# The row of norm factors as two F32R products instead of one F32 product, and none for the last attention stage

## The chip, the cores and the metric

One core of a Trainium2 chip runs the kernel; seven others are not used. The metric is the device time of one execution in microseconds, the median of several runs.

## The reference

Two transformer blocks of two layers each are applied to x, 256 tokens by 1024 features, in float32. The first block has four mixers side by side in each layer (neighbourhood, differential, dilated and latent attention), an output projection and a gated feed forward of width 2816; then a norm. The second block has a feed forward, stick-breaking attention, two feed forwards, sliding-window attention and a last feed forward. Each of the ten stages begins with the same norm:

```python
def rms_norm(x, g):
    xf = x.astype(jnp.float32)
    y = xf * lax.rsqrt(jnp.mean(xf * xf, axis=-1, keepdims=True) + EPS)
    return (y * g.astype(jnp.float32)).astype(x.dtype)
...
        h = rms_norm(x, ffn_norm[l])
        x = x + (jax.nn.silu(h @ w_gate[l]) * (h @ w_up[l])) @ w_down[l]
```

## The kernel before

The ten stages follow each other as h0, hf0, h1, hf1, hf2, hsb, hf3, hf4, hsw, hf5: "h" is an attention stage (layer 0, layer 1, stick-breaking, sliding window), "hf" a feed forward. The names are those of the `Turned` objects; a class object holds a stage's sums of squares, mean and factor r.

Precision: a float32 matrix is used as an upper part in F32R (w_hi, written by ScalarE) and a lower part, the rest (w_lo, one tensor_tensor of VectorE that reads raw and w_hi, lines 1592, 1602 and 1606, here called a split). A product is then three F32R products, or two where one of them is 512 wide (lines 663 to 665, 766, 767). Weights come in tiles of 2048 columns through three slots, loaded by SyncE's queue.

The norm is not applied to x. TensorE transposes x, the products are made from the unscaled values, and the factor of each token is multiplied in afterwards. Where a result has the tokens in its partitions, the factor is a column r (128x2, one column for each of the two token tiles). Where a result is transposed, tokens along the free axis, the factor is needed as a row of 256 values in every partition:

- ScalarE sums the squares of x (line 1232); GpSimd adds them, forms the mean and the power -0.5 (`norm`, `rstd_of`, lines 2192 to 2221), which gives r.
- GpSimd multiplies the 128x128 identity by each column of r and by -1 and writes the two halves of row_diag (line 2226, two tensor_scalars of 128x128, F32).
- TensorE multiplies a matrix whose elements are all -1 (`ones`) by row_diag into PSUM bank 7 (`row_sums`, line 691, an F32 product with 256 columns). With the two signs each partition then holds the row r.
- VectorE copies it to `row` (line 1620) and uses it by lines 1669 and 1694.

Each engine runs its program in the order written. `row_sums` is called behind the first half of the second gate tile in a feed forward (behind the whole of it in hf2), after the first transposed group in h0 and h1, and after the first half of the second group in hsb. hsw needs no row and calls no row_sums, but GpSimd makes its diagonals there too. In h0 and h1, bank 7 is next used by `latent_up` (line 980), which waits until VectorE has copied the row. In hf2 the norm factor of two norms is combined, so its r has a longer chain (lines 2203 to 2218).

GpSimd goes on with its own work behind the diagonals: scale_of in a feed forward (line 2231), the latent factors and rotations in h0 and h1 (2194, 2197, 2264 to 2291), the head factors in hsw (2336 to 2346), which end in line 2346, whose result VectorE needs for the keys (line 2110).

In hsb VectorE makes F32R copies of two constant matrices ahead of the first head pair, later_r and ones_r (lines 2024 and 2025), both parts of the tile `logs`. `logs` has 2048 columns, the last 256 of them unused.

Of the kernel before, what the change touches and what calls it, by code (L numbers as in the profile page):

```python
# [7 lines left out]
F32 = mybir.dt.float32  # L8
F32R = mybir.dt.float32r
I32 = mybir.dt.int32  # L10
ALU = mybir.AluOpType
# [3 lines left out]
P = 128  # L15
D = 1024
S = 256
NT = S // P
# [142 lines left out]
def program(nc, i, out):  # L161
    ctx = ExitStack()
    with ctx:
        def sb(name, shape, dt=F32):
            return ctx.enter_context(nc.sbuf_tensor(name, shape, dt))
# [3 lines left out]
        def signal(name, by=1):  # L169
            signals.append(Signal(ctx.enter_context(nc.semaphore(name)), by))  # L170
            return signals[-1]
# [11 lines left out]
        logs = sb("logs", [P, 2048], F32R)  # L183
        const = sb("const", [P, CW])
# [3 lines left out]
        small = sb("small", [P, 1600])  # L188
        junk = sb("junk", [P, 512])
        row = sb("row", [P, S])  # L190
        row_diag = sb("row_diag", [P, S])
        ffT = sb("ffT", [P, 4, 2 * S], F32R)
        pos_i = sb("pos_i", [P, NT], I32)
        ps = ctx.enter_context(nc.psum_tensor("ps", [P, 8, 512], F32))
# [5 lines left out]
        ident = const[:, C_IDENT:C_IDENT + P]  # L200
        ones = const[:, C_ONES:C_ONES + P]
# [3 lines left out]
        def cols(n):  # L205
            a = taken[0]
            taken[0] += n
            assert taken[0] <= 1600
            return small[:, a:a + n]

        def gain(base, c):
# [4 lines left out]
        d_ident, d_x, d_const, d_gains = (signal(n, 16) for n in ("d_ident", "d_x", "d_const", "d_gains"))  # L216
# [8 lines left out]
        turned, used, product, p_row, p_gains, p_t5 = (  # L225
            signal(n) for n in ("p_turned", "p_used", "p_product", "p_row", "p_gains", "p_t5"))
# [19 lines left out]

        scaled, heads_scaled, sunk, rotated_sw = (signal(n) for n in ("g_scaled", "g_heads_scaled", "g_sunk", "g_rotated_sw"))
        keys_scaled, final_gained = signal("v_keys_scaled"), signal("g_final_gain")
        halves, rstd, row_diagged, up_scaled, g_na, keys_copied, rotated_g, diff_g, mixed_g = (
            signal(n) for n in ("g_half", "g_rstd", "g_row_diag", "g_up_scale", "g_na", "g_keys", "g_rotated", "g_diff",  # L250
                                "g_mixed"))
# [105 lines left out]
        lat_r = {l: cols(4) for l in range(2)}  # L357
        diff_ss, diff_mean, diff_r = ({l: cols(NT * H) for l in range(2)} for _ in range(3))
        head_ss, head_mean, neg_r = (cols(2 * 18).rearrange("p (t h) -> p t h", t=NT) for _ in range(3))
        sw_r2, sw_r8, rope_sin = cols(2), cols(2), cols(2 * 16)  # L360
        sw_stats = cols(4 * 12).rearrange("p (b n) -> p b n", b=4)
        stats = cols(4 * 14).rearrange("p (g n) -> p g n", g=4)
# [21 lines left out]
        diff_normed = work[:, 3840:4352].rearrange("p (t n) -> p t n", t=NT)  # L384

        logs_hi, logs_lo = (logs[:, 768 * k:768 * k + 768].rearrange("p (h s) -> p h s", h=2) for k in range(2))
        later_r, ones_r = logs[:, 1536:1536 + P], logs[:, 1536 + P:1536 + 2 * P]
        IN_PARTS = (0, 1, 2, 3, 4)
        lam_rows = junk[:, 0:LAYERS * 4 * 32]
# [177 lines left out]
        NEXT_EARLY = {0: 4, 1: 3, "sb": 3, "sw": 3, "f0": 2, "f1": 2, "f2": 3, "f3": 4, "f4": 3, "f5": 4}  # L567

        ADDED_BEFORE = {0: None, "f0": 0, 1: "f0", "f1": 1, "f2": None, "sb": "f2", "f3": "sb", "f4": "f3", "sw": "f4", "f5": "sw"}
        FIRST_TURNED = {0: 1, 1: 1, "sb": 0, "sw": None}  # L570


# [81 lines left out]
        def tensor_program(e, w):  # L654
# [3 lines left out]
            def wait_bank(b):  # L658
                if b in bank_free:
                    w.wait_ge(*bank_free[b])  # L660
# [25 lines left out]

            def row_sums(t_):
                w.wait_ge(row_diagged, t_.name)
                w.wait_ge(d_const, "const")
                wait_bank(7)  # L690
                e.matmul(ps[:, 7, 0:S], ones, row_diag[:, :], start=True, stop=True).then_inc(*p_row.inc(t_.name))
                bank_free[7] = (row_done, t_.name)

            def column_half(m, g, n, half_):
# [10 lines left out]
                for at, (j, k) in list(enumerate(places))[mid * half_:mid if half_ == 0 else None]:  # L705
# [24 lines left out]
                    if stop:  # L730
                        bank_free[b] = evacuated(m, g, i_)
                        if m != "sb" and turned_ and g == FIRST_TURNED[m] and i_ == 0:
                            row_sums(t_)
# [855 lines left out]
        def vector_program(e, w):  # L1589
# [48 lines left out]
            def column_half(m, g, n, half_):  # L1638
# [18 lines left out]
                for k in ended(m, g, n, half_):  # L1657
                    col, width, c_to, scales = columns_of(m, g)
                    b, done = (2 * g + k) % 3, evacuated(m, g, k)
                    if done[0] is proj_a:  # L1660
                        continue
                    if c_to is not None and g == FIRST_TURNED[m] and k == 0:
                        copy_row(t_)
# [47 lines left out]
            def add_to_x(stage, n, t, done, scale):  # L1711
                b = (0 if stage in MIXERS else 4) + 2 * n + t
                xs = x[:, t, 512 * n:512 * n + 512]
                w.wait_ge(*done)
                before = ADDED_BEFORE[stage]
                if stage == "f2":
# [192 lines left out]
            def t5_bias():  # L1909
                w.wait_ge(p_t5, "t5")  # L1910
                e.tensor_tensor(t5_line, ps[0:8, 6, 0:T5_SPAN], t5_const[0:8, 1, :], ALU.add).then_inc(*v_t5.inc("line"))
# [70 lines left out]
            def first_layer():  # L1982
                at = 0
                for step in ORDER[l]:
                    kind = step[0]
                    if kind == "project":
                        if l == 0 and at == 1:
                            t5_bias()
                        if l == 0 and at == 10:
                            load_rows()  # L1990
                        at += 1
                        column_half(l, *step[1:])
                    elif kind == "latent":
                        latent()
                    elif kind == "latent_up":
                        latent_up()
                    elif kind == "latent_turn":
                        turn_heads(2, MLA_D, (TURNED, SCORE[1]), 4, (l, "k"), 1.0)
                    elif kind == "score":
                        first_tops(step[1])  # L2000
                    elif kind == "scale":
                        first_inverse(step[1])
                    elif kind == "combine":
                        first_combine(step[1])
                    elif kind == "turn" and step[2] == 1:
                        first_copy(step[1])
                    elif kind == "value":
                        first_mixed(step[1])
                    elif kind == "diff_end":
                        diff_end()  # L2010
                    elif kind == "diff_turn":
                        diff_turn()
                    elif kind == "split":
                        split(in_tiles[l][0][0] + step[1], step[2])
                out_rest(l)
# [3 lines left out]
            def stick_keep(p):  # L2019
                b0 = 4 + 2 * (p % 2)  # L2020
                a, lk = stick_memory(p)
                if p == 0:
                    w.wait_ge(d_const, "const")
                    e.tensor_copy(later_r, later)
                    e.tensor_copy(ones_r, ones)
                w.wait_ge(sb_abs, (p, "ln"))
                if p >= 2:
                    w.wait_ge(*((sb_keep, (p - 2, "lo")) if p - 2 in IN_PARTS else (sb_later, p - 2)))
                e.scalar_tensor_tensor(out=lk, in0=ps[:, b0:b0 + 2, 0:384], scalar=0.0, in1=a, op0=ALU.max, op1=ALU.add
                                       ).then_inc(*sb_keep.inc((p, "kept")))  # L2030
                w.wait_ge(sb_keep, (p, "kept"))
                e.tensor_tensor(diagonal(lk), diagonal(lk), causal, ALU.mult).then_inc(*sb_keep.inc((p, "masked")))
# [159 lines left out]
        def pool_program(e, w):  # L2192
# [10 lines left out]
            def norm(t_):  # L2203
                if t_.name == "hf2":

                    w.wait_ge(squared, ("final", 1, 1))
                    sum_squares(y_ss, y_s2, "final")
                    rstd_of(y_s2, y_mean1, y_r1, D, "final")
                    w.wait_ge(rstd, "final")
                    w.wait_ge(squared, (t_.name, 1, 1))  # L2210
                    sum_squares(t_.ss, t_.s2, t_.name)
                    e.tensor_tensor(y_rr, y_r1, y_r1, ALU.mult).then_inc(*rstd.inc("y_rr"))
                    w.wait_ge(rstd, "y_rr")
                    e.tensor_tensor(y_r, t_.s2, y_rr, ALU.mult).then_inc(*rstd.inc("y_r"))
                    w.wait_ge(rstd, "y_r")
                    rstd_of(y_r, y_mean, y_r2, D, "y_r2")
                    w.wait_ge(rstd, "y_r2")
                    e.tensor_tensor(t_.r, y_r1, y_r2, ALU.mult).then_inc(*rstd.inc(t_.name))
                else:
                    w.wait_ge(squared, (t_.name, 1, 1))  # L2220
                    sum_squares(t_.ss, t_.s2, t_.name)
                    rstd_of(t_.s2, t_.mean, t_.r, D, t_.name)
                w.wait_ge(rstd, t_.name)
                w.wait_ge(d_ident, "ident")
                for t in range(NT):
                    last = e.tensor_scalar(row_diag[:, P * t:P * t + P], ident, t_.r[:, t:t + 1], -1.0, ALU.mult, ALU.mult)
                last.then_inc(*row_diagged.inc(t_.name))

            def feed_forward(k):
# [220 lines left out]
```

## Time and profile before

| what | value |
|---|---|
| median of 3 runs | 1599.82 us (1598.77 to 1600.3) |
| the profiled execution | 1599.28 us, its span 1597.5 us |
| TensorE, matmuls | 1577.7 us busy, 99% |
| TensorE, weight loads | 1343.1 us, 84% |
| VectorE | 1028.1 us, 64% |
| ScalarE | 837.8 us, 52% |
| GpSimd | 145.5 us, 9% |
| granted clock of TensorE | 1.000 |
| DMA | mean 172 GB/s |

The span runs from the first to the last instruction; the profiled execution's own time has 1.8 us more around it. An engine's busy time counts its executed instructions. TensorE is hardly ever idle, so the kernel's time is the sum of its products plus the few places where TensorE waits for another engine. VectorE and ScalarE mostly convert weights ahead of TensorE, and GpSimd is idle nine tenths of the time; what they do matters where TensorE waits for it.

In the rows, line numbers (L691) are those of the kernel, PE is TensorE, PEld its weight loads, DVE VectorE, ACT ScalarE, POOL GpSimd. In a row, out<-in names the tiles.

### The profile page before, as it was taken

What the parts mean: (1) busy time and instruction counts of PE and PEld (TensorE: products, weight loads), DVE (VectorE), ACT (ScalarE), POOL (GpSimd) and SP (SyncE); (2) the same over time, 40 slices, a digit from 0 to 9 for tenths busy, and PEclk for the clock granted to TensorE, in tenths of its full rate; (3) what the DMA queues carried; (4) which work ended last, traced back from release to release, by engine and by line L of the source; (5) the groups of instructions that cost most, each with busy time, mean ns of one, the idle gap of its engine ahead of it and who ended that gap; (6) DMA issues with size and microseconds to landing.
All of it is one profiled execution on the core that took longest, in us unless ns stands there. A gap on an engine that the chain in (4) does not pass through costs nothing.

```text
span 1597.5 us, 21823 instructions
## 1 busy us (share of the span) xinstructions
PE 1577.7 (99%) x9021; PEld 1343.1 (84%) x9021; DVE 1028.1 (64%) x1280; ACT 837.8 (52%) x1136; POOL 145.5 (9%) x198
## 2 busy tenths in 40 slices
PE   8999999999999999999999999999999999999998
PEld 7888888888888888888888878888888888688887
DVE  5866655667666666765566756565665567766665
ACT  5555444456554444644456765444544446664443
POOL 2240000022300000200000000000000004500000
PEclk9999999999999999999999999999999999999999
DMA  9534555643356555556545345555555553346552
GB/s 310 142 118 157 186 186 189 205 159 106 106 185 197 186 184 184 184 186 188 189 161 175 132 132 185 185 184 191 177 186 186 190 177 133 100 165 204 188 180 86
DMA packets 206684, 274.07 MB, mean 172 GB/s; under 512 B 14980, under 2 KB 173786, under 8 KB 206586
## 3 DMA queue, kind: packets, MB, share of 16 engines
q1 hardware_dynamic: 206446, 272.64, 52.8%
q8 instruction: 71, 1.16, 0.3%
q14 instruction: 27, 0.22, 0.0%
q10 hardware_dynamic: 140, 0.04, 0.0%
HBM read 271.53 MB, written 1.13 MB: 171 GB/s over the span
## 4 chain that ended last, share of the span: by engine, by line
PE 90%; DVE 3%; ACT 3%; POOL 2%; issue 1%; DMA 1%; SPq 0%; ACTq 0%; DVEq 0%
PE ps L767 30%; PE ps L766 13%; PE ps L663 13%; PE ps L664 12%; PE ps L665 12%; PE ps L770 2%; PE ps L861 1%; PE ps L871 1%; PE ps L891 1%; DVE w_lo L1602 1%; ACT work L1517 1%; DMA work<-in_t_table 1%; DVE work L2126 1%; ACT junk L1232 0%; PE ps L673 0%
## 5 line engine op out<-in xcount | busy, mean ns | idle before, releaser
L767 PE MATMUL ps<-hT,w_hi 128*128 128x512 f32 x2112 | 738.9, 398 | 0.3 <-DVE work L1686 0.2
L1606 DVE TENSOR_TENSOR w_lo<-raw,w_hi 128x2048 fp32r<-128x2048 f32 (+1 forms) x198 | 451.3, 2285 | 282.5 <-ACT w_hi L1212 282.5
L1212 ACT ACTIVATE w_hi<-raw 128x2048 fp32r<-128x2048 f32 (+1 forms) x198 | 377.6, 1908 | 298.6 <-PE ps L767 168.6
L766 PE MATMUL ps<-hT,w_lo 128*128 128x256 f32 x1848 | 520.5, 282 | 0.0
L767 PEld LDWEIGHTS ps<-hT,w_hi 128*128 128x128 f32 x2112 | 384.6, 188 | 78.9 <-DVE x L1720 1.3
L766 PEld LDWEIGHTS ps<-hT,w_lo 128*128 128x128 f32 x1848 | 349.6, 189 | 10.0
L663 PE MATMUL ps<-w_hi,ffT 128*128 128x512 f32 x576 | 229.4, 398 | 1.1 <-DVE ffT L1708 1.1
L664 PE MATMUL ps<-w_lo,ffT 128*128 128x512 f32 x576 | 227.5, 395 | 0.0
L665 PE MATMUL ps<-w_hi,ffT 128*128 128x512 f32 x576 | 227.0, 394 | 0.0
L1602 DVE TENSOR_TENSOR w_lo<-raw,w_hi 128x1024 fp32r<-128x1024 f32 x108 | 143.4, 1339 | 31.2 <-ACT w_hi L1209 31.0
L663 PEld LDWEIGHTS ps<-w_hi,ffT 128*128 128x128 f32 x576 | 108.0, 187 | 26.5 <-issue 3.2
L665 PEld LDWEIGHTS ps<-w_hi,ffT 128*128 128x128 f32 x576 | 107.9, 187 | 26.5
L664 PEld LDWEIGHTS ps<-w_lo,ffT 128*128 128x128 f32 x576 | 108.1, 188 | 25.5
L1309 ACT ACTIVATE work<-work 128x512 f32<-128x512 f32 x66 | 41.8, 633 | 158.9 <-DVE work L1694 158.9
L1209 ACT ACTIVATE w_hi<-raw 128x1024 fp32r<-128x1024 f32 x108 | 111.2, 1052 | 11.6 <-PE ps L665 9.4
L663 PE MATMUL ps<-w_hi,hT 128*128 128x256 f32 (+2 forms) x320 | 110.3, 345 | 0.5 <-DVE w_lo L1592 0.5
L665 PE MATMUL ps<-w_hi,hT 128*128 128x256 f32 (+2 forms) x320 | 104.8, 328 | 0.0
L664 PE MATMUL ps<-w_lo,hT 128*128 128x256 f32 (+2 forms) x320 | 104.8, 328 | 0.0
L1699 DVE TENSOR_TENSOR work<-work,ps 128x512 f32<-128x512 f32 x66 | 45.5, 689 | 83.1 <-ACT work L1303 83.1
L663 PE MATMUL ps<-hT,w_hi 128*128 128x256 f32 x320 | 93.8, 293 | 0.0
L664 PE MATMUL ps<-hT,w_hi 128*128 128x256 f32 x320 | 90.4, 283 | 0.0
L665 PE MATMUL ps<-hT,w_lo 128*128 128x256 f32 x320 | 90.4, 282 | 0.0
(211 smaller groups left out, 1744.8 us busy)
## 6 DMA issues: line engine op xcount, KB each, us to landing
raw<-in_ffn_w_gate_up SPq DMA_DIRECT2D x176, 512.0 KB, 4.7
raw<-in_ffn_w_down SPq DMA_DIRECT2D x44, 1024.0 KB, 4.9
raw<-in_w_gate SPq DMA_DIRECT2D x44, 512.0 KB, 4.0
raw<-in_w_up SPq DMA_DIRECT2D x44, 512.0 KB, 5.0
raw<-in_w_down SPq DMA_DIRECT2D x22, 1024.0 KB, 4.9
raw<-in_w_in SPq DMA_DIRECT2D x18, 1024.0 KB, 5.8
raw<-in_sb_w_in SPq DMA_DIRECT2D x12, 1024.0 KB, 5.1
raw<-in_w_o SPq DMA_DIRECT2D x16, 512.0 KB, 4.6
```

What stands on the lines that cost most here:

```text
L663: e.matmul(o, a_hi, b_hi, start=start, stop=False)
L664: e.matmul(o, a_hi, b_lo, start=False, stop=False)
L665: return e.matmul(o, a_lo, b_hi, start=False, stop=stop)
L766: e.matmul(ps[:, j, 0:S], lo[:, q, s], hT_hi[:, cc, :], start=False, stop=False, skip_group_check=True)
L767: last = e.matmul(ps[:, j, :].rearrange("p (a s) -> p a s", a=2), hi[:, q, s], hT[:, :, cc, :], start=start, stop=stop, skip_group_check=True)
L770: last = e.matmul(ps[:, j, 0:S], lo[:, q, s], hT_hi[:, cc, :], start=False, stop=False, skip_group_check=True)
L1209: e.activation(hi[:, k], r[:, k], ACT.Copy).then_inc(*hi_split.inc(n if half_ else (n, 0)))
L1212: e.activation(hi, r, ACT.Copy).then_inc(*hi_split.inc(n))
L1309: e.activation(s, s, ACT.Silu).then_inc(*silu_done.inc((k, g)))
L1602: e.tensor_tensor(lo[:, k], r[:, k], hi[:, k].bitcast(F32), ALU.subtract).then_inc(*lo_split.inc(n if half_ else (n, 0)))
L1606: e.tensor_tensor(lo, r, hi.bitcast(F32), ALU.subtract).then_inc(*lo_split.inc(n))
L1699: e.tensor_tensor(m, m, ps[:, 2:4, 0:S], ALU.add).then_inc(*up_summed.inc((k, g)))
```

## The change

The row is made from an upper and a lower part of r. GpSimd writes minus_r, which is -r rounded to F32R; r_lo is r + minus_r, what the rounding left. Two diagonals of minus_r go to row_hi (the unused 256 columns of `logs`, F32R), and two of -r_lo to the new F32R tile row_lo. TensorE multiplies ones_r, the F32R copy of the -1 matrix, by row_hi and by row_lo and adds both in bank 7. Two waits are added inside GpSimd's chain (for minus_r and for r_lo), and one, except in h0, for the row product of the stage before, which has read the old row_hi and row_lo. The copy ones_r is made by VectorE in the first layer, ahead of its sixth projection step, instead of in hsb, and there waits for the constants; TensorE waits for that copy in place of the constants. For hsw no diagonals are made.

```diff
-        row_diag = sb("row_diag", [P, S])
+        row_lo = sb("row_lo", [P, S], F32R)
+        minus_r = sb("minus_r", [P, NT], F32R)
...
+        row_hi = logs[:, 1536 + 2 * P:2048]
...
+        ROW_BEFORE = {"hf0": "h0", "h1": "hf0", "hf1": "h1", "hf2": "hf1", "hsb": "hf2", "hf3": "hsb", "hf4": "hf3",
+                      "hsw": "hf4", "hf5": "hf4"}
...
             def row_sums(t_):
                 w.wait_ge(row_diagged, t_.name)
-                w.wait_ge(d_const, "const")
+                w.wait_ge(ones_split, "ones")
                 wait_bank(7)
-                e.matmul(ps[:, 7, 0:S], ones, row_diag[:, :], start=True, stop=True).then_inc(*p_row.inc(t_.name))
+                e.matmul(ps[:, 7, 0:S], ones_r, row_hi, start=True, stop=False)
+                e.matmul(ps[:, 7, 0:S], ones_r, row_lo[:, :], start=False, stop=True).then_inc(*p_row.inc(t_.name))
                 bank_free[7] = (row_done, t_.name)
...
+                        if l == 0 and at == 5:
+                            w.wait_ge(d_const, "const")
+                            e.tensor_copy(ones_r, ones).then_inc(*ones_split.inc("ones"))
...
                     e.tensor_copy(later_r, later)
-                    e.tensor_copy(ones_r, ones)
...
                 w.wait_ge(rstd, t_.name)
                 w.wait_ge(d_ident, "ident")
+                if t_.name == "hsw":
+                    return
+
+                if t_.name != "h0":
+                    w.wait_ge(p_row, ROW_BEFORE[t_.name])
+                e.tensor_scalar(minus_r[:, :], t_.r, -1.0, None, ALU.mult).then_inc(*minus_done.inc((t_.name, "hi")))
+                w.wait_ge(minus_done, (t_.name, "hi"))
+                e.tensor_tensor(r_lo, t_.r, minus_r[:, :].bitcast(F32), ALU.add).then_inc(*minus_done.inc((t_.name, "lo")))
                 for t in range(NT):
-                    last = e.tensor_scalar(row_diag[:, P * t:P * t + P], ident, t_.r[:, t:t + 1], -1.0, ALU.mult, ALU.mult)
+                    e.tensor_scalar(row_hi[:, P * t:P * t + P], ident, minus_r[:, t:t + 1].bitcast(F32), None, ALU.mult)
+                w.wait_ge(minus_done, (t_.name, "lo"))
+                for t in range(NT):
+                    last = e.tensor_scalar(row_lo[:, P * t:P * t + P], ident, r_lo[:, t:t + 1], -1.0, ALU.mult, ALU.mult)
                 last.then_inc(*row_diagged.inc(t_.name))
```

## Rows read from the trace of the kernel before

**Rows 1.** The page's first part: busy time of TensorE, its share, instructions.

```profile
PE 1577.7 (99%) x9021; PEld 1343.1 (84%) x9021; DVE 1028.1 (64%) x1280; ACT 837.8 (52%) x1136; POOL 145.5 (9%) x198
```

**Rows 2.** The page's fourth part: the chain that ended last, by engine.

```profile
PE 90%; DVE 3%; ACT 3%; POOL 2%; issue 1%; DMA 1%; SPq 0%; ACTq 0%; DVEq 0%
```

**Rows 3.** Line 691 alone: durations in ns (min/median/max), first and last start.

```profile
L691 PE MATMUL ps<-row_diag,const x18: 377/377/483, 31.6 to 1421.6; 128*128 128x256 f32 x18
```

**Rows 4.** Timeline, TensorE in hf2: start, us, line, what, [idle before <-releaser].

```profile
656.42 0.59 PE L691 MATMUL ps<-row_diag,const 128*128 128x256 f32 x2
656.67 0.47 PE L766 MATMUL ps<-hT,w_lo 128*128 128x256 f32 x1
656.97 0.39 PE L767 MATMUL ps<-hT,w_hi 128*128 128x512 f32 x1
```

**Rows 5.** Timeline, TensorE in h0, around the row product.

```profile
31.44 0.28 PE L665 MATMUL ps<-hT,w_lo 128*128 128x256 f32 x1
31.56 0.60 PE L691 MATMUL ps<-row_diag,const 128*128 128x256 f32 x2
32.77 1.53 PE L980 MATMUL ps<-w_up_q,work 128*128 128x384 f32 x4 [0.61 <-DVE row L1620]
```

**Rows 6.** Timeline, GpSimd and TensorE in hf0.

```profile
146.66 0.73 POOL L2226 TENSOR_SCALAR row_diag<-const,small 128x128 f32<-128x128 f32 x2
...
151.45 0.59 PE L691 MATMUL ps<-row_diag,const 128*128 128x256 f32 x2
```

**Rows 7.** Timeline, GpSimd and VectorE in hf2.

```profile
650.39 0.19 POOL L2194 TENSOR_SCALAR small<-small 128x2 f32<-128x2 f32 x1
650.67 0.69 POOL L2197 TENSOR_TENSOR small<-small 128x2 f32<-128x2 f32 x1
...
651.74 0.73 POOL L2226 TENSOR_SCALAR row_diag<-const,small 128x128 f32<-128x128 f32 x2
...
652.72 4.49 DVE L1606 TENSOR_TENSOR w_lo<-raw,w_hi 128x2048 fp32r<-128x2048 f32 x2
```

**Rows 8.** Timeline, VectorE and GpSimd in h0, a two-column instruction under a split.

```profile
30.06 1.23 DVE L1602 TENSOR_TENSOR w_lo<-raw,w_hi 128x1024 fp32r<-128x1024 f32 x1 [0.18 <-ACT w_hi L1209]
...
30.23 1.10 POOL L2194 TENSOR_SCALAR small<-small 128x2 f32<-128x2 f32 x1
```

**Rows 9.** Timeline, VectorE and GpSimd in h0, the diagonals.

```profile
20.49 4.73 DVE L1602 TENSOR_TENSOR w_lo<-raw,w_hi 128x1024 fp32r<-128x1024 f32 x4 [2.11 <-ACT w_hi L1209]
...
20.98 4.39 POOL L2226 TENSOR_SCALAR row_diag<-const,small 128x128 f32<-128x128 f32 x2
29.16 0.19 POOL L2194 TENSOR_SCALAR small<-small 128x2 f32<-128x2 f32 x1 [3.78 <-ACT junk L1232]
```

**Rows 10.** Timeline, VectorE, GpSimd (its first diagonal) and TensorE in hsb.

```profile
833.72 2.36 DVE L1602 TENSOR_TENSOR w_lo<-raw,w_hi 128x1024 fp32r<-128x1024 f32 x2 [1.13 <-ACT w_hi L1209]
...
834.19 2.05 POOL L2226 TENSOR_SCALAR row_diag<-const,small 128x128 f32<-128x128 f32 x1
...
836.65 0.70 PE L691 MATMUL ps<-row_diag,const 128*128 128x256 f32 x2 [0.62 <-POOL row_diag L2226]
...
837.30 0.28 PE L664 MATMUL ps<-hT,w_hi 128*128 128x256 f32 x1
```

**Rows 11.** Timeline, VectorE and GpSimd in hsw.

```profile
1332.83 2.29 DVE L1606 TENSOR_TENSOR w_lo<-raw,w_hi 128x2048 fp32r<-128x2048 f32 x1 [2.23 <-ACT w_hi L1212]
...
1333.70 1.48 POOL L2346 TENSOR_TENSOR small<-small 128x4 f32<-128x4 f32 x1
```

**Rows 12.** Timeline, VectorE and TensorE in hsb: the copy of the ones, a later wait.

```profile
853.58 0.22 DVE L2025 CAST logs<-const 128x128 fp32r<-128x128 f32 x1
853.71 0.95 DVE L2029 SCALAR_TENSOR_TENSOR arena<-ps,arena 128x768 f32<-128x768 f32 x1
...
863.44 0.44 PE L1052 MATMUL ps<-logs 128*128 128x128 f32 x2 [0.55 <-DVE logs L2036]
```

**Rows 13.** Busy time by stretches, 0 to 15 us: engines, granted clock, DMA share, GB/s.

```profile
0.00:15.00 15.00, 9.76 (x51) 8.04 (x52) 4.63 (x10) 6.42 (x12) 0.69 (x7) 1.00 0.87 285
```

More of the change, by code:

```diff
@@ L248, in program @@
         keys_scaled, final_gained = signal("v_keys_scaled"), signal("g_final_gain")
+        ones_split, minus_done = signal("v_ones"), signal("g_minus_r")
         halves, rstd, row_diagged, up_scaled, g_na, keys_copied, rotated_g, diff_g, mixed_g = (
@@ L359, in program @@
         head_ss, head_mean, neg_r = (cols(2 * 18).rearrange("p (t h) -> p t h", t=NT) for _ in range(3))
+        r_lo = cols(NT)
         sw_r2, sw_r8, rope_sin = cols(2), cols(2), cols(2 * 16)
```

## The prediction

> **What bounds the kernel now.** I read the head of the page first: TensorE is busy 99% of the span, and the chain that ended last is 90% TensorE work [rows 1, 2]. So a microsecond of TensorE work that goes is a microsecond of the kernel, and so is a microsecond that TensorE is made to wait. Everything else matters only by the wait it causes. Then I read line 691, the product the change rewrites: 18 records [rows 3] for nine products, so an F32 product with 256 columns is executed as two passes. Last I went through the timeline of GpSimd beside VectorE and TensorE, since GpSimd makes the operand of that product: where its last instruction ends, and when TensorE wants it.
>
> **TensorE, nine row products.** In the stage hf2 line 691 starts at 656.42; behind it lie one F32R product of 256 columns and then line 767 at 656.97 [rows 4]. An F32R product of 256 columns occupies 31.56 - 31.44 = 0.12 us [rows 5]. So the F32 product costs 656.97 - 656.42 - 0.12 = 0.43 us. Two F32R products cost 0.24, so 0.19 is saved. Five stages (hf0, hf1, hf3, hf4, hf5) have nothing else at the product: 5 x 0.19 = -0.93 us.
>
> In the two first layers (h0, h1) TensorE goes on only when VectorE has copied the row: the product starts at 31.56 and ends at 32.16, and line 980 waits 0.61 us for the copy [rows 5]. With F32R the second product starts at 31.68 and ends, by the 0.28 of such a record, at 31.96, 0.20 earlier; the copy and line 980 move with it: 2 x 0.20 = -0.40 us.
>
> **GpSimd, the longer chain.** Before, two tensor_scalars over 128x128 made the diagonals, 0.73 us together where nothing disturbs them [rows 6], 0.365 each. Now come a two-column multiplication, a wait, a two-column addition, two diagonals for the upper part and two for the lower. A two-column instruction takes 0.19, and the next that waits for it starts 0.28 after its start [rows 7]. Undisturbed: 0.28 + 0.17 + 4 x 0.365 = 1.9 us instead of 0.73. In hf0 the diagonals start at 146.66 and would end at 148.6, TensorE wants them at 151.45 [rows 6]: 2.9 us of cover. hf1, hf3, hf4 and hf5 repeat that pattern (four stages), and cost nothing.
>
> Three places are disturbed, because VectorE's splits read two tensors in SBUF and GpSimd is kept out meanwhile. The rows: a two-column instruction that began at 30.23 under a split of 30.06 to 31.29 lasted 1.10 us instead of 0.19, to 31.33 [rows 8]. A 128x128 tensor_scalar needs more: in h0 two of them took 4.39 us, from 20.98 to 25.37, beside four splits in a row from 20.49 to 25.22 [rows 9], so two ends of splits each, not one. I read this as two accesses, one for the factor column and one for the matrix.
>
> *h0 and h1.* Start 20.98 under splits that end at 25.22. The two small ones pass at the first two ends, the first diagonal at the next two (25.4), the other three without cover (26.5), or by the next split's end, some 27.7. The next GpSimd work waits for ScalarE until 29.16 [rows 9] and TensorE wants the row at 31.56: hidden. If all six waited for the end of every split it would be about 29.1, still hidden. h1 repeats h0 (one stage). Should its last diagonals fall under the next splits, the latent factors behind them on GpSimd start somewhat later; who reads these, lines 1896 and 1412, must first have the product of line 980, which comes after the row's [rows 5]. Cost 0, at most some tenths.
>
> *hsb.* TensorE already waits 0.62 us for the diagonals here [rows 10]. The chain starts at 834.19, under two splits from 833.72 to 836.08. Before, the first diagonal came through at 836.24. Now the small multiplication passes at the end of the first split (834.9), the small addition at the end of the second (836.1), and then four diagonals at 0.365 follow, while VectorE waits for the row: 837.57 instead of 836.59. TensorE starts 0.98 later and saves its 0.19: +0.78 us. Bounds: if nothing passes at 834.9, 837.85 and +1.06; if both small ones passed there, one diagonal as well, 837.2 and +0.4.
>
> *hf2.* Its norm factor comes latest of all the feed forwards; the diagonals start at 651.74 [rows 7], TensorE wants them at 656.42 [rows 4], and VectorE begins two splits of 2.25 us at 652.72, to 657.21 [rows 7]. Now: small ones to 652.2, first diagonal to 652.54, second from 652.53 and caught or just through; the third and fourth lie under the splits. The third needs two ends (655.0 and 657.2), the fourth 0.365 more: 657.3 to 658.0, I take 657.9. VectorE does not go on to a third split, since its next instruction is the copy of the row. TensorE starts its product 1.5 us late, pays about 0.1 for filling again (as behind the wait at 836.65, where the product costs 837.30 - 836.65 - 0.12 = 0.53 instead of 0.43 [rows 10]) and saves 0.19: +1.4 us. Bounds: 657.4 gives +0.9; 658.1 (second diagonal also stuck to the end) gives +1.6. If the third passes at 655.0 and the fourth too, TensorE never waits: -0.19.
>
> **hsw.** The diagonals of the last attention stage had no reader. Without them GpSimd's next factors come up to 0.73 earlier. The last of them (line 2346), for which VectorE waits to make the keys, started at 1333.70 and was kept to 1335.18 by a split that began at 1332.83 [rows 11]. 0.73 earlier it starts at 1332.97, and is kept by the same split to the same end: 0. If it slips ahead, VectorE starts the keys a little sooner: -0.1.
>
> **VectorE.** The copy of the ones moves from hsb to the first layer: 0.14 us from its start to the next instruction's [rows 12]. In hsb VectorE runs without a gap from it to the logs that TensorE waits 0.55 us for at 863.44 [rows 12]: -0.14. In h0 VectorE waits for the row product anyway (the copy at 32.2), so +0. The constants it now waits for have arrived, since TensorE passed the same wait at 31.56 without idling.
>
> **Sum.** -0.93 - 0.40 + 0.78 + 1.4 + 0 - 0.14 = +0.7 us. The profiled execution took 1599.28 us, span 1597.5; it would be 1600.0 (span 1598.2). The median of the runs, 1599.82, lies 0.54 higher, so I say 1600.5.
>
> **Rivals.**
> 1. The waits don't grow. If GpSimd gets through in hf2, 1.4 + 0.19 less: 1598.9; if also hsb stays at its 0.62 us, 0.98 less again: 1597.9. For it speaks that in quiet the chain of hf2 would end at 651.74 + 1.9 = 653.6, 2.8 us ahead of TensorE; against, that GpSimd got nothing but ends of splits in all three disturbed places.
> 2. A 128x128 instruction of GpSimd needs one end of a split, not two, and then keeps VectorE out itself. In hf2 the third diagonal is then through at 655.0 + 0.37 = 655.4 and the fourth at 657.2 + 0.37 = 657.6, 0.3 earlier than I take; hsb is unchanged. 1600.2. Against it stand the two instructions of h0, which used up four ends [rows 9], and the one of hsb, which began under the first of two splits and ended 0.16 after the second [rows 10]. The Trainium skill, SBUF — State Buffer, section "Who interferes with whom", has this rule: whichever of the two engines issues first holds the shared interface for its whole instruction, and the other is blocked. For the two-column instruction of rows 8 the trace agrees.
> 3. GpSimd gets nothing until a run of splits is over: hf2 +1.6 and hsb +1.06 give 1601.0.
> 4. Slower than before by more than can be measured: the waits of TensorE (about 1.5 us each in hf2 and hsb) make the clock fall. The granted clock is 1.00 in the first 15 us, in which TensorE was busy for 9.76 us only [rows 13], so the row speaks against it. At 1.2 instead of 2.4 GHz each microsecond of work costs another; it decides once more than 2.5 us in all are spent there, and with 5 us the time is 1605.5. The Trainium skill, TensorE: Matmul & The Clock Gate, section "Why this matters for your kernels", warns that idle gaps between bursts of matmuls bring the lower clock back; the row shows no such fall for waits of these lengths.
> 5. The edit doesn't do what it says: F32R products against a stationary F32R matrix might take two passes each. Then the pair costs 0.48 instead of 0.24 at nine places, 2.2 more: 1602.7. Against it: the products of lines 665 and 766 are F32R and have one record each [rows 4, 5].
>
> **How the numbers follow.** Forecast with both waits grown 0.62, rival 2 0.10, rival 3 0.10, rival 1 0.14, rivals 4 and 5 0.02 each. The forecast's own bounds are 1599.5 to 1601.0 (hsb +0.4 to +1.06, hf2 +0.9 to +1.6), and the three runs of before lie up to 1.05 from their median. From the lowest case (1597.9) to the third rival with that doubt and a part of the fifth: 1597.7 to 1602.4. What a measurement of this kernel can tell from no change is about 0.2%, 3.2 us: only rival 4 or a disturbed comparison goes beyond. Faster 0.02, same 0.95, slower 0.03.
>
> **What would show it.** Right: line 691 in hf0 with 0.24 us from its start to the next product; a wait of TensorE for the last lower diagonal of about 1.4 us in hf2 and 1.6 us in hsb; in hf2 a diagonal of over 2 us; no wait in h0, h1 and the other feed forwards. Wrong: no wait in hf2, a diagonal of h0 ending after 31.5, a clock under 1.00, or line 980's wait in h0 grown.

## The result, and the profile after

| kernel | median | runs | ratio to before, 95% interval |
|---|---|---|---|
| before | 1600.06 us | 6 (1598.77 to 1602.75) | |
| after | 1594.09 us | 6 (1592.51 to 1594.79) | 0.9959 [0.9949, 0.9968] |

The change makes the kernel faster by 0.41%, 5.97 us by the medians. The forecast was 1600.5 us with a range down to 1597.7: the sign of the sum was wrong, and the time lies outside the range. The profiled execution of after has a span of 1591.8 us, 5.7 less than before's.

The page of after, busy time first, then the chain that ended last, by engine [rows 1, 2], then the costliest groups of its fifth part (in each group: busy us, mean ns of one, then the idle time ahead):

```profile
PE 1569.6 (99%) x9021; PEld 1345.5 (85%) x9021; DVE 1028.4 (65%) x1280; ACT 836.6 (53%) x1136; POOL 165.2 (10%) x232
...
PE 90%; ACT 3%; DVE 3%; POOL 2%; issue 1%; DMA 0%; SPq 0%; ACTq 0%; DVEq 0%; POOLq 0%
...
L775 PE MATMUL ps<-hT,w_hi 128*128 128x512 f32 x2112 | 737.6, 397 | 0.3 <-DVE work L1694 0.2
L670 PE MATMUL ps<-w_hi,ffT 128*128 128x512 f32 x576 | 226.8, 394 | 1.4 <-DVE ffT L1716 1.4
L672 PE MATMUL ps<-w_hi,ffT 128*128 128x512 f32 x576 | 224.6, 390 | 0.0
L671 PE MATMUL ps<-w_lo,ffT 128*128 128x512 f32 x576 | 224.2, 389 | 0.0
```

The same groups of before:

```profile
L767 PE MATMUL ps<-hT,w_hi 128*128 128x512 f32 x2112 | 738.9, 398 | 0.3 <-DVE work L1686 0.2
L663 PE MATMUL ps<-w_hi,ffT 128*128 128x512 f32 x576 | 229.4, 398 | 1.1 <-DVE ffT L1708 1.1
L664 PE MATMUL ps<-w_lo,ffT 128*128 128x512 f32 x576 | 227.5, 395 | 0.0
L665 PE MATMUL ps<-w_hi,ffT 128*128 128x512 f32 x576 | 227.0, 394 | 0.0
```

TensorE still sets the end and has as many records as before, yet 8.1 us less busy time, though the nine row products were to save only 1.7. The three groups that fell are the products of the feed forwards' last matrix, with ffT as the stationary operand, which no line of the diff touches: 2.6, 3.3 and 2.4 us. Their records overlap (390 ns long, one every 230), so the pace has to be read from the starts. TensorE's timeline in hf2, the first and the 24th product of a run without an interruption, before:

```profile
662.50 0.40 PE L663 MATMUL ps<-w_hi,ffT 128*128 128x512 f32 x1
...
667.87 0.39 PE L665 MATMUL ps<-w_hi,ffT 128*128 128x512 f32 x1
```

and after:

```profile
661.11 0.39 PE L670 MATMUL ps<-w_hi,ffT 128*128 128x512 f32 x1
...
666.33 0.39 PE L672 MATMUL ps<-w_hi,ffT 128*128 128x512 f32 x1
```

23 steps take 5.37 us before and 5.22 after. The feed forwards hold 1515 such steps (one product of this kind behind another). Their sum is 355.28 us before and 346.75 after: **8.5 us less**. The mean of the 1508 of them that are under 0.3 us is 233.4 ns before and 227.5 after. ffT also serves the output projections of h0, h1 and hsb as stationary operand; their 137 steps take 0.4 us less. Together that is 9.0 us, more than the whole gain. Matching the products of the two traces in order tells where the rest went; the table gives the start of the same product, after minus before:

```
at (us, before)   137   322   456   640   826   843   949  1136  1321  1408  1596
after - before   +0.4  -1.0  -1.4  -3.2  -2.9  -0.1  -0.4  -2.0  -3.8  -3.8  -5.6
stage up to it   h0    hf0   h1    hf1   hf2  hsb's wait hsb hf3   hf4   hsw   hf5
```

Each undisturbed feed forward gives 1.4 to 1.8 us, hf2 none (its wait eats the gain) and hsb costs 2.5. The steps of the prediction can be read one by one. TensorE at the row product of hf0, in after:

```profile
151.86 0.28 PE L698 MATMUL ps<-logs 128*128 128x256 f32 x1
151.97 0.28 PE L699 MATMUL ps<-row_lo,logs 128*128 128x256 f32 x1
152.09 0.39 PE L775 MATMUL ps<-hT,w_hi 128*128 128x512 f32 x1
```

The pair costs 152.09 - 151.86 = 0.23 us, without a wait. Its two waits, in hf2 and hsb:

```profile
655.12 0.39 PE L698 MATMUL ps<-logs 128*128 128x256 f32 x1 [1.73 <-POOL row_lo L2247]
...
835.20 0.39 PE L698 MATMUL ps<-logs 128*128 128x256 f32 x1 [2.04 <-POOL row_lo L2247]
```

### The profile page after: what moved, and what is told of

Its sections match the earlier page's. It is cut to its first block, busy times and chain, and to the rows that moved or that the text cites. A ratio compares the mean times of both kernels' runs of the same rounds, so it can differ in the third digit from the quotient of the medians.

```text
span 1591.8 us, 21866 instructions
## 1 busy us (share of the span) xinstructions
PE 1569.6 (99%) x9021; PEld 1345.5 (85%) x9021; DVE 1028.4 (65%) x1280; ACT 836.6 (53%) x1136; POOL 165.2 (10%) x232
## 4 chain that ended last, share of the span: by engine, by line
PE 90%; ACT 3%; DVE 3%; POOL 2%; issue 1%; DMA 0%; SPq 0%; ACTq 0%; DVEq 0%; POOLq 0%
PE ps L775 30%; PE ps L774 13%; PE ps L670 13%; PE ps L672 12%; PE ps L671 12%; PE ps L778 2%; PE ps L869 2%; PE ps L879 1%; PE ps L899 1%; DVE w_lo L1610 1%; ACT junk L1240 1%; ACT work L1525 1%; DVE work L2136 1%; PE ps L680 0%; DMA work<-in_t_table 0%
## 5 line engine op out<-in xcount | busy, mean ns | idle before, releaser
L775 PE MATMUL ps<-hT,w_hi 128*128 128x512 f32 x2112 | 737.6, 397 | 0.3 <-DVE work L1694 0.2
L775 PEld LDWEIGHTS ps<-hT,w_hi 128*128 128x128 f32 x2112 | 384.5, 188 | 78.4 <-DVE x L1728 1.3
L670 PE MATMUL ps<-w_hi,ffT 128*128 128x512 f32 x576 | 226.8, 394 | 1.4 <-DVE ffT L1716 1.4
L672 PE MATMUL ps<-w_hi,ffT 128*128 128x512 f32 x576 | 224.6, 390 | 0.0
L671 PE MATMUL ps<-w_lo,ffT 128*128 128x512 f32 x576 | 224.2, 389 | 0.0
```

What stands on the lines that cost most here:

```text
L670: e.matmul(o, a_hi, b_hi, start=start, stop=False)
L671: e.matmul(o, a_hi, b_lo, start=False, stop=False)
L672: return e.matmul(o, a_lo, b_hi, start=False, stop=stop)
L775: last = e.matmul(ps[:, j, :].rearrange("p (a s) -> p a s", a=2), hi[:, q, s], hT[:, :, cc, :], start=start, stop=stop, skip_group_check=True)
```

## Why the address of ffT moved, and the experiments

`sb` places the tiles one behind another in each partition. minus_r (two columns; it takes 32 bytes) is declared ahead of ffT, so ffT begins 32 bytes later: at byte 221056, a multiple of 128, instead of 221024, which is 96 past one. **Theory A:** this address, and nothing that the row product does, makes the down products faster; the rest of the change costs about nothing. **Theory B:** the change itself does it (F32R in place of F32 in bank 7, less work of some engine beside the products), and the address is an accident.

### Before, with ffT 32 bytes further

```diff
+        pad = sb("pad", [P, 8])
         ffT = sb("ffT", [P, 4, 2 * S], F32R)
```

> The kernel before, with 32 unused bytes per partition declared ahead of ffT, and nothing else. In the kernel before, ffT begins at byte 221024 of a partition (a multiple of 32, not of 64); with the new two-column tile minus_r ahead of it, it begins at 221056 (a multiple of 128). Theory A (the place of ffT): the down products, whose stationary operand is ffT, take 227 ns from start to start instead of 233, over 1716 of them -10.3 us: 1589.7. Theory B (the F32R row product or the absence of an F32 product among the F32R ones makes the feed forwards faster): no change, 1600.1, slots of 233 ns.

1591.57 us (4 runs, 1590.32 to 1593.4), before 1600.52 beside it, ratio 0.9944 [0.9928, 0.9961]. The same run of products in its trace:

```profile
661.94 0.40 PE L664 MATMUL ps<-w_hi,ffT 128*128 128x512 f32 x1
...
667.18 0.39 PE L666 MATMUL ps<-w_hi,ffT 128*128 128x512 f32 x1
```

23 steps in 5.24 us; mean step 227.5 ns (taken as above), sum of the 1515 steps 346.78 us. An unread tile of 32 bytes and no other edit brings the whole gain, and more: theory B falls. (The expectations count 1716 products with ffT stationary; it is 1728, of which 1652 have another behind them, 1515 in the feed forwards.)

### The change, with ffT at its old place

```diff
-        minus_r = sb("minus_r", [P, NT], F32R)
         ffT = sb("ffT", [P, 4, 2 * S], F32R)
         pos_i = sb("pos_i", [P, NT], I32)
+        minus_r = sb("minus_r", [P, NT], F32R)
```

> The changed kernel with minus_r declared behind all other tiles, so that ffT lies at byte 221024 again; every instruction stays. Theory A: down products back at 233 ns, +10.3 us on 1594.1: 1604.4, slower than before by what the two longer waits and the clock cost less what the row products save. Theory B: 1594.1, slots of 227 ns.

1601.34 us (10 runs, 1599.14 to 1604.81), ratio 1.0009 [0.9999, 1.0019]; mean step 233.4 ns, sum 355.26 us.

```profile
663.86 0.39 PE L670 MATMUL ps<-w_hi,ffT 128*128 128x512 f32 x1
...
669.23 0.39 PE L672 MATMUL ps<-w_hi,ffT 128*128 128x512 f32 x1
```

5.37 us for the 23 steps, as before. So everything that the prediction priced comes to +0.09%, -0.01% to +0.19% by the interval, where it had +0.04% (0.7 us). The forecast lies inside that interval, and so does a cost of about 3 us, which is what the single terms come to when each is read from the traces (the account of after, further down). That the two numbers are near does not show that the terms were right.

### Other places for ffT

```diff
+        pad = sb("pad", [P, 16])
         ffT = sb("ffT", [P, 4, 2 * S], F32R)
```

> The kernel before with 64 unused bytes ahead of ffT, which then begins at 221088: another place, but again a multiple of 32 only. Theory A with a boundary of 64 or 128 bytes: 233 ns and 1600. A theory in which any other distance to the tiles in front helps: 227 ns and 1590.

The other has `[P, 24]`.

> The kernel before with 96 unused bytes ahead of ffT, which then begins at 221120, a multiple of 64 but not of 128. If a start at a multiple of 64 bytes is enough: 227 ns and 1590. If it takes 128: 233 ns and 1600.

64 bytes: one time of 1600.7 us, mean step 233.3 ns. 96 bytes: one time of 1599.15 us, 233.3 ns. Of four places (96, 0, 32 and 64 past a multiple of 128) only the multiple of 128 gives 227.5. The last lies at a multiple of 64, and that isn't enough.

### The row product later

```diff
+                    if m == "sb" and (g, half_) == (1, 1) and at == mid + 5:
+                        row_sums(t_)
...
-                if m == "sb" and (g, half_) == (1, 0):
-                    row_sums(t_)
...
-                    if g == 1 and part == 0 and at == (15 if k == 2 else 7):
+                    if g == 1 and (part, at) == ((1, 4) if k == 2 else (0, 7)):
```

> The changed kernel with the row product of hf2 called five pairs of gate products later and that of hsb five triples of products later than before, so that TensorE has work while GpSimd is kept out. In the changed kernel TensorE waited 1.73 us in hf2 and 2.04 in hsb, and after the second of these its granted clock fell, some 17 products taking 93 ns longer each (1.5 us). Theory (these waits and the clock behind them are the cost of the change): both waits fall to under 0.3 us, no lower clock in hsb, 1594.1 - 1.6 - 1.8 - 1.5 = 1589.2, or some tenths more where VectorE's copy of the row comes too late for what follows. Rival (TensorE then waits elsewhere for the later row, as for the first down product of hf2): 1592 or more, with a new wait of over 1 us behind the row.

1590.47 us (4 runs), before 1599.77, ratio 0.9936 [0.9919, 0.9952]. TensorE's timeline, at the row product and at what comes late instead, in hf2 and hsb:

```profile
655.91 0.39 PE L698 MATMUL ps<-logs 128*128 128x256 f32 x1
...
660.53 0.47 PE L670 MATMUL ps<-w_hi,ffT 128*128 128x512 f32 x1 [0.23 <-DVE ffT L1716]
...
834.75 0.39 PE L698 MATMUL ps<-logs 128*128 128x256 f32 x1
...
839.53 0.71 PE L1048 MATMUL ps<-qkT 64*128 64x256 f32 x4 [0.84 <-DVE qkT L1677]
```

Both waits for the diagonals are gone. In hsb the row, now later, makes the scaled queries late, and 0.84 us come back there; in hf2 0.23. Beside after's 3.77 us of waits, 2.7 are saved, and the medians differ by 3.6 (1594.09 and 1590.47, from two sets of runs). The expected 1589.2 lies within the four runs (1588.2 to 1591.32); the theory left 0.4 us of waits where 1.07 remained. The clock stayed at 1.00 behind both places, but fell to 0.66 from 15 to 20 us and once more near 1360, so moving the row product does not rid the kernel of such falls.

### The upper diagonals with two operations

```diff
-                    e.tensor_scalar(row_hi[:, P * t:P * t + P], ident, minus_r[:, t:t + 1].bitcast(F32), None, ALU.mult)
+                    e.tensor_scalar(row_hi[:, P * t:P * t + P], ident, minus_r[:, t:t + 1].bitcast(F32), 1.0, ALU.mult, ALU.mult)
```

> The changed kernel with a second operation (times 1.0) in the two upper diagonals. In its trace an upper diagonal takes 0.61 us undisturbed and a lower one 0.37, with the same sizes; the lower one has two operations, the upper one has one. Theory (the form with one operation is the slower one on GpSimd): 0.37 us each, the wait in hsb shorter by 0.48 to 1.56 us, that in hf2 by some 0.2. Rival (the factor column or the place of row_hi is what costs): 0.61 us as before.

One time, 1589.0 us. The view of the tile in after has the upper diagonals (L2244) and the lower (L2247) as min/median/max in ns:

```profile
L2244 POOL TENSOR_SCALAR logs<-const,minus_r x18: 604/616/4742, 22.2 to 1413.7; 128x128 fp32r<-128x128 f32 x18
L2247 POOL TENSOR_SCALAR row_lo<-const,small x18: 368/374/1094, 25.5 to 1414.7; 128x128 fp32r<-128x128 f32 x18
```

GpSimd's timeline in hsb with two operations, pairs of instructions:

```profile
830.99 0.72 POOL L2244 TENSOR_SCALAR logs<-const,minus_r 128x128 fp32r<-128x128 f32 x2
831.69 0.71 POOL L2247 TENSOR_SCALAR row_lo<-const,small 128x128 fp32r<-128x128 f32 x2
```

The pair of upper diagonals takes 0.72 us in place of 1.20: the rival falls. And the view of TensorE's waits (us in total, times, longest) gives

```profile
PE ps L698 <- POOL row_lo L2247: 2.8, 2, 1.5
```

where after has 3.8 and 2.0. The form without the multiplication by 1.0 costs 0.24 us more each. The wait in hsb is 1.54 us, 0.50 less, as expected; that in hf2 is 1.27, 0.46 less where some 0.2 was expected. The one time lies 4.6 us under after's profiled execution, and only 1.0 of that is waits. In after's trace the clock fell twice, at 14 to 17 us and behind hsb's wait, at about 1.4 us each; in this one it did not fall there. That makes 3.8 of the 4.6 us, and the part of the clock can't be laid to the edit by a single time.

### Which addresses count for the gate products

In the gate products w_hi or w_lo is the stationary operand and hT the moving one. Those of 512 columns (L775, 2112 of them) step at 235.9 ns in after, slower than the down products have become. hT, w_hi and w_lo all lie at multiples of 128. All kernels here shorten `small` by its unused columns and keep ffT at a multiple of 128; they differ in the pads around hT and w_hi. In each of them the pads add up to 128 bytes, so the tiles behind the pads lie 128 bytes further than in after. The kernel with hT in place is therefore the one to compare the others with hT moved to.

```diff
+        pad_a = sb("pad_a", [P, 8])
         hT = ...
+        pad_b = sb("pad_b", [P, 24])
```

> The changed kernel with only hT 32 bytes behind a multiple of 128 (all other large tiles at multiples of 128, ffT too). hT is the moving operand of the gate products (512 columns, 236.6 ns from start to start before one of 256; 117.6 for those of 256) and the stationary one of the 256-wide and 416-wide products of h0, h1, hsb and hsw. If the place of the stationary operand is what counts: gate slots as they were, slots of products with stationary hT longer. If that of the moving operand: gate slots longer. Down products 227 ns in both.

The same pads around w_hi, in place of hT:

> The changed kernel with only w_hi 32 bytes behind a multiple of 128. w_hi is stationary in the gate products of 512 columns (236.6 ns) and moving in two of three down products (227 ns). Stationary counts: gate products of 512 columns longer, down products 227. Moving counts: two of three down products longer, gate products as they were.

No pad ahead of hT, `[P, 32]` behind it:

> The changed kernel with 128 unused bytes behind hT: hT at its old place, a multiple of 128, and every later tile 128 bytes further (small is shortened, so ffT lies at 219904). In the run with hT 32 bytes off, the gate products of 512 columns took 230.2 ns instead of 235.9. Theory A (hT off the multiple of 128 did that): 236 ns here again. Theory B (the 128 bytes further on of w_hi and w_lo did it): 230 ns here. Down products 227 in both.

`[P, 16]` ahead and behind:

> The same with hT 64 bytes behind a multiple of 128. If any place of hT other than a multiple of 128 serves the gate products: 230 ns. If the distance of 32 matters: 236 ns or a value between.

| kernel | one time | gate products of 512 | a gate pair, 512 and 256 | down products |
|---|---|---|---|---|
| after | 1594.09 (median) | 235.9 ns | 353.4 ns | 227.5 ns |
| hT 32 past a multiple of 128 | 1587.19 | 230.2 | 347.9 | 226.7 |
| hT 64 past it | 1590.71 | 233.6 | 352.3 | 227.6 |
| all others 128 bytes further, hT in place | 1591.9 | 231.4 | 351.6 | 227.4 |
| w_hi 32 past it | 1602.32 | 233.1 | 352.3 | 232.7 |

The first gate column is the mean of nearly 1600 steps from a product of 512 columns to one of 256, the second the mean from one product of 512 columns to the next with one of 256 between. The second is what the kernel pays. In the kernel with 96 bytes ahead of ffT the pair took 352.7 where before has 353.6, though no operand of it had moved, so differences of about 1 ns are not to be read.

By the first column alone, moving everything but hT (231.4) gives most of what the kernel with hT 32 bytes off has (230.2), and neither theory's number came. By the pair, the 128 bytes of the others are worth 1.8 ns, and hT's own 32 bytes 3.7 more (351.6 to 347.9); 64 bytes of hT are worth nothing (352.3). The products with hT stationary got slower: with 512 columns from 243.0 and 229.5 ns to 245.8 and 232.9, most of it in the kernel with hT in place too (245.2 and 232.2). w_hi off its multiple of 128 makes the down products slow again though ffT is where it was good, and all three kinds of them (231.4, 233.0 and 233.8 ns), not the two that read w_hi.

In the fourth row hT, w_hi, w_lo and ffT all lie at multiples of 128 and the gate pace still changes. So "a multiple of 128 for the stationary operand" is refuted as a rule; that it is a relation between the addresses of the two operands would fit the fourth and fifth rows, but was not singled out.

### All that helped together

hT's pads and two operations, without and with the row product later (at 3 instead of 4 in hf2, at mid + 3 instead of mid + 5 in hsb):

> The changed kernel with hT 32 bytes off and the second operation, rows where they were. Expected 1587.2 - 1.0 = 1586.2; the place of hT is worth 9 us over the changed kernel's 1594.1 less what the clock takes in some executions.

> The changed kernel with hT 32 bytes off, a second operation in the upper diagonals, and the row products of hf2 and hsb later by four pairs and three triples of products. Alone these gave 1587.2 (hT off, one time, with three short stretches of the lower clock), waits of 2.8 instead of 3.8 us, and no wait for the diagonals with 0.84 + 0.23 us of new waits behind. Theory (they add up): 1587.2 - 3.8 + 0.7 = 1584. Rival (a later row only moves the wait): as the run without it, 1586.

| kernel | median | ratio to before |
|---|---|---|
| hT's place, two operations | 1582.26 us (4 runs) | 0.9880 [0.9863, 0.9896] |
| and the row product later | 1580.33 us (4 runs) | 0.9871 [0.9856, 0.9885] |

TensorE's wait for row_lo in each of them, the first with the row product where the change has it:

```profile
PE ps L700 <- POOL row_lo L2249: 2.9, 2, 1.6
```

```profile
PE ps L700 <- POOL row_lo L2249: 0.2, 1, 0.2
```

The second is the fastest kernel found, 13.8 us under after by the medians. The intervals of these two overlap: the 1.9 us of the later row product alone are within what the measurement leaves open. The traces say more: 2.7 us of waits are gone, and neither the scaled queries nor ffT makes TensorE wait longer than without it, so at this place the wait is not merely moved. Both medians lie some 4 us under what was expected (1586.2 and 1584). The expectations started from the single time of 1587.19, in whose trace the clock fell three times, at 1.5 to 1.7 us each.

## Why the prediction was wrong

**The step that failed** is the sum: -0.93 - 0.40 + 0.78 + 1.4 + 0 - 0.14. It has terms for instructions, waits and moves, and none for the three edited tile declarations, so the 1728 products with ffT stationary, which the diff does not touch, were taken at no change without a reason. minus_r's 32 bytes ahead of ffT were worth -9.0 us, more than ten times the sum. No rival had it: four were about the row product and its operand, one about the clock. What could have raised the doubt is in the trace of before: products of 512 columns step at 236.1 ns in the gates and at 233.4 with ffT stationary, and nothing in the prediction asked why two kinds of F32R product of the same shape differ.

**Right:**
- Row product: 0.24 forecast for the pair, 0.23 measured; one record each, so rival 5 falls. (5 x 0.19 is 0.95, not 0.93, which leaves the sum at +0.7.)
- h0, h1 and five feed forwards: no wait for the diagonals. In h0 the last lower diagonal ends at 26.18 us (forecast 26.5, or some 27.7), long before TensorE wants the row. Line 988's wait (980 before) is still 0.61 us, so it moved with its product.
- hsw: line 1111's wait for the keys of line 2120 is 0.9 us in both: 0, as said.
- hsb: the small operations pass at the first and the second end of a split, then the diagonals follow one another, as drawn. Rival 1 falls.
- hf2: a diagonal of over 2 us under the splits; TensorE waits.

**Right in mechanism, off in size:** the two waits. Forecast 1.4 us in hf2 and 1.6 in hsb, measured 1.73 and 2.04. GpSimd in hsb, and VectorE's pair of splits beside it, in after:

```profile
831.33 0.84 POOL L2240 TENSOR_SCALAR minus_r<-small 128x2 fp32r<-128x2 f32 x1
832.24 1.02 POOL L2242 TENSOR_TENSOR small<-small,minus_r 128x2 f32<-128x2 f32 x1
833.25 1.20 POOL L2244 TENSOR_SCALAR logs<-const,minus_r 128x128 fp32r<-128x128 f32 x2
834.43 0.72 POOL L2247 TENSOR_SCALAR row_lo<-const,small 128x128 fp32r<-128x128 f32 x2
```

```profile
830.85 2.36 DVE L1610 TENSOR_TENSOR w_lo<-raw,w_hi 128x1024 fp32r<-128x1024 f32 x2 [1.12 <-ACT w_hi L1217]
```

The term "four diagonals at 0.365" was mis-sized: the two upper ones, with one operation, take 0.61 us each, 0.48 more in all, and that is the 0.44 by which hsb's wait exceeds its forecast. With two operations the waits are 1.54 us in hsb and 1.27 in hf2. In hf2 the order was a little different:

```profile
648.53 0.24 POOL L2240 TENSOR_SCALAR minus_r<-small 128x2 fp32r<-128x2 f32 x1
648.85 0.20 POOL L2242 TENSOR_TENSOR small<-small,minus_r 128x2 f32<-128x2 f32 x1
649.03 5.34 POOL L2244 TENSOR_SCALAR logs<-const,minus_r 128x128 fp32r<-128x128 f32 x2
654.35 0.72 POOL L2247 TENSOR_SCALAR row_lo<-const,small 128x128 fp32r<-128x128 f32 x2
```

```profile
649.49 4.49 DVE L1614 TENSOR_TENSOR w_lo<-raw,w_hi 128x2048 fp32r<-128x2048 f32 x2
```

The second upper diagonal (not the third of the four) is caught from 649.62 to 654.37, 4.74 us, beyond the ends of both splits; the lower two follow at 0.37 each. With two operations it is the third, as forecast:

```profile
647.32 0.73 POOL L2244 TENSOR_SCALAR logs<-const,minus_r 128x128 fp32r<-128x128 f32 x2
648.02 4.87 POOL L2247 TENSOR_SCALAR row_lo<-const,small 128x128 fp32r<-128x128 f32 x2
```

So a 128x128 tensor_scalar here needed two ends of splits, and rival 2 falls; rival 3 as well, since in hsb the small ones passed between splits. The Trainium skill, SBUF — State Buffer, section "Who interferes with whom", has an instruction blocked until the other engine's ends; for the instructions of two columns (0.84 and 1.02 us, one end each) the trace agrees, for the one of 128x128, which outlasted two, the measurement decides.

**Rival 4, the clock, came in part.** It was given 0.02 for a loss of 5 us. The windows of after behind hsb's wait (length, then busy and count of PE, PEld, DVE, ACT, POOL, granted clock, DMA share, GB/s):

```profile
832.00:836.00 4.00, 1.97 (x16) 1.76 (x16) 1.46 (x3) 1.66 (x2) 3.07 (x6) 1.00 0.97 308
836.00:842.00 6.00, 6.00 (x32) 5.57 (x31) 4.81 (x6) 2.01 (x2) 0.00 (x0) 0.72 0.53 179
842.00:850.00 8.00, 8.00 (x45) 6.49 (x44) 1.37 (x2) 6.17 (x7) 0.00 (x0) 1.00 0.64 205
```

Before, the same stretch:

```profile
836.00:842.00 6.00, 5.38 (x36) 4.97 (x36) 4.58 (x7) 2.28 (x3) 0.59 (x2) 1.00 0.70 233
```

TensorE was busy for half of the 4 us up to 836, and then had a granted clock of 0.72 of 2.4 GHz, so part of the stretch at 1.2 GHz: some 17 products took about 93 ns longer each, some 1.5 us. With the longer wait (1.42) less the cheaper product that makes the 2.5 to 2.7 us that the table shows around hsb. Behind hf2's 1.73 us the clock stayed at 1.00 in this execution; in the kernel with ffT at its old place it fell there:

```profile
656.00:659.00 3.00, 2.63 (x12) 2.32 (x13) 1.36 (x3) 0.63 (x1) 0.50 (x2) 0.79 1.05 354
```

Six of the kernels have both waits in full (after, the one with ffT at its old place, the four with pads at hT or w_hi): 1.73 to 1.77 us in hf2 and 2.04 to 2.15 in hsb. Their traces show a lower clock right behind the wait in three of six cases in hf2 and in four of six in hsb (0.57 to 0.72 over the 3.5 to 6 us behind it), at 1.4 to 1.7 us each; no trace has it behind both but that with hT in place. Behind the four waits of 1.27 to 1.62 us in the two kernels with two operations and the row product at its place it never fell. So the fall goes with these waits often and not each time; that shorter ones escape it rests on four cases.

The row that spoke against it, a clock of 1.00 in the first 15 us [rows 13], did not carry over to a stretch in mid-kernel. The Trainium skill, TensorE: Matmul & The Clock Gate, section "Why this matters for your kernels", warned of idle gaps; this trace agrees, with a wait of 2.04 us ahead of the 0.72, though the price was 1.5 us and not 5.

**The account of after** then is: -9.0 for the products with ffT stationary, -1.7 for nine row products at 0.19 (two of them through line 988), +1.7 and +1.4 for the waits that grew by 1.73 and 2.04 - 0.62, +1.5 for the clock: -6.1 us. Without the -9.0 it is +2.9 where the forecast had +0.7: the waits were 0.9 short and the clock was not in it, and +2.9 still lies within the interval of the kernel with ffT at its old place. The account leaves out two things that differ between executions: the clock also fell in the first layer of this one,

```profile
15.00:20.00 5.00, 5.00 (x22) 4.88 (x22) 2.94 (x7) 4.84 (x13) 0.87 (x3) 0.74 1.04 385
```

where before had 1.00 and 31 products in the same 5 us; and TensorE's wait for a table by DMA at 13 us (line 1001 before, 1009 after) was 1.2 us instead of 2.0. That fall is not the row product's: the kernel before with 32 bytes ahead of ffT has it too (0.66 in the same 5 us). With -0.8 for the table, -0.2 for the row product and -0.1 for the output projection, h0's +0.4 in the table puts the fall at about +1.5. Both counted, the account gives -5.4 and misses the measured -5.7 by 0.3 us, which stays unassigned (0.14 of it is the copy taken out of hsb, by the forecast).

## What to carry to other kernels

A tile added or resized moves every tile declared behind it, and that is an edit of its own: list the new addresses of what TensorE reads, and to measure an edit alone, put its new tiles last. Where one engine sets the time, compare the step from start to start of each kind of product between two kernels before explaining anything else; if products of one shape differ in pace, try 32 to 128 bytes of padding ahead of their operands, and measure each place. Where one product leads to the next, judge the pair and not one step of it. A chain of small operations on an idle engine isn't free when another engine's instructions keep it out: here moving its reader behind the run of splits took away 2.7 us of waits, and shortening the chain 1.0. A single time of this kernel can be some 1.5 us off for each fall of the clock in it, so look at the granted clock before comparing single times.

## What the runs showed that had not been expected

- The place of ffT within 128 bytes is worth 5.9 ns of 233.4 in each of 1508 steps; of four places one is fast. hT 32 bytes off and the tiles behind it 128 further are worth 5.4 ns of 353.4 in each gate pair, 3.7 of them by hT's own 32 bytes, and w_hi's place changes the pace of the down products. What relation of the addresses counts stays open: in which places of both operands the step is short was not mapped.
- A tensor_scalar of GpSimd over 128x128 takes 0.61 us with one operation and 0.37 with two (F32R out, F32 in).
- The granted clock fell after seven of twelve waits of 1.73 to 2.15 us at the row product, at a price of about 1.5 us, and after none of four of 1.27 to 1.62. It fell in the first layer too, in 8 of 14 traces, among them one with the row product as before.
